# The transposes of two RMSNorms take the raw block, with weights and 1/rms applied later, and the expert sums and gathers are re-timed

## The edit

TensorE transposes `x` itself for both norms, without a wait for the norm. The norm's weights are applied by ScalarE as it copies the transposed block out of PSUM, as columns `g1T` and now also `g2T` (one more small load, and one more transpose in each layer). 1/rms of the first norm is applied as the projection's results are copied out, and as half of it in the tanh of the gates; 1/rms of the second multiplies the expert scores in the exponential of their softmax. VectorE no longer writes `hn` in the first norm; in the second it still does, for the dots, but after the transposes, and ScalarE takes both transposed halves before it squares the block. Constants move: LEAD 5 to 6, SUM_AT 14 to 12, the gelu's tanh one tick earlier and the expert weights two ticks earlier; the key scores of unit 1 come right after their query; of the last 12 sums of the kernel four go to VectorE.

```diff
@@ -33,8 +33,8 @@
...
 DVE_ROWS = (2, 5, 8, 11, 14)
-LEAD = 5
-SUM_AT = 14
+LEAD = 6
+SUM_AT = 12
 GELU_C, GELU_S = 0.044715, 0.7978845608028654
@@ -107,7 +107,9 @@
...
 def by_vector(n):
-    return n // (TOPK * PH) < STEPS - 1 and n % TOPK in DVE_ROWS
+    if n // (TOPK * PH) < STEPS - 1:
+        return n % TOPK in DVE_ROWS
+    return n >= TOPK * UNITS - 12 and n % 3 == 0
 
@@ -163,6 +165,7 @@
...
 FIRST = TK["q"][0][15] + 1 - TICKS
+SECOND = TK["q"][1][15] + 1 - TICKS
 EARLY = 10
...
@@ -251,12 +255,14 @@
...
         rl = sb("rl", [P, HEADS])
-        stat = sb("stat", [P, 8])
+        stat = sb("stat", [P, 12])
+        r1, half_r1 = stat[:, 5:6], stat[:, 6:7]
         eps = sb("eps", [P, 1])
...
         g1T = sb("g1T", [P, 8])
+        g2T = sb("g2T", [P, 8])
         subT = sb("subT", [P, DEPTH, PK, P])
@@ -485,12 +491,14 @@
...
                     sp.dma_start(rawg[:, :], gains[l].rearrange("(k c) -> k c", c=P)).then_inc(n_landed, 16)
+                    sp.dma_start(rawg2[:, :], norm2_g[l].rearrange("(k c) -> k c", c=P)).then_inc(n_landed, 16)
                     small_params(sp, l)
...
                 sp.dma_start(rawg[:, :], gains[0].rearrange("(k c) -> k c", c=P)).then_inc(n_landed, 16)
+                sp.dma_start(rawg2[:, :], norm2_g[0].rearrange("(k c) -> k c", c=P)).then_inc(n_landed, 16)
                 for s in range(STEPS):
@@ -765,14 +773,18 @@
...
                     if b == 0:
-                        pe.wait_ge(n_landed, 16 * (l + 1))
+                        pe.wait_ge(n_landed, 32 * (l + 1))
                         aux_free("gain1")
-                        tp(paux[:, 0:8], rawg[:, :], ident[0:8, 0:8]).then_inc(aux_full, 1)
+                        tp(paux[:, 0:8], rawg[:, :], ident[0:8, 0:8])
+                        tp(paux[:, 8:16], rawg2[:, :], ident[0:8, 0:8]).then_inc(aux_full, 1)
                     yield TK["hT0"]
-                    pe.wait_ge(h_done, 2 * s + 1)
-                    turn("hT0", [hn[:, b, k * P:(k + 1) * P] for k in range(4)])
+                    if s < NB:
+                        pe.wait_ge(x_landed[b], 16)
+                    else:
+                        pe.wait_ge(x_done, s - NB + 1)
+                    turn("hT0", [x[:, b, k * P:(k + 1) * P] for k in range(4)])
                     yield TK["hT1"]
-                    turn("hT1", [hn[:, b, k * P:(k + 1) * P] for k in range(4, 8)])
+                    turn("hT1", [x[:, b, k * P:(k + 1) * P] for k in range(4, 8)])
                     yield TK["small"][0][0]
@@ -800,11 +812,11 @@
...
                     yield from chunk(L_OUT, J_OUT, TK["out"])
-                    yield T_NORM2 + 2
-                    pe.wait_ge(h_done, 2 * s + 2)
-                    turn("h2T0", [hn[:, b, k * P:(k + 1) * P] for k in range(4)])
-                    yield T_NORM2 + 4
-                    turn("h2T1", [hn[:, b, k * P:(k + 1) * P] for k in range(4, 8)])
+                    yield T_NORM2 - 1
+                    pe.wait_ge(pmm_dve, dve_jobs(JOBS * s + J_OUT + 1))
+                    turn("h2T0", [x[:, b, k * P:(k + 1) * P] for k in range(4)])
+                    yield T_NORM2 + 1
+                    turn("h2T1", [x[:, b, k * P:(k + 1) * P] for k in range(4, 8)])
                     for hd in range(PH):
@@ -853,7 +865,9 @@
...
                         key_scores(0)
-                    if -1 <= g < UNITS - 2 and j == KEYS_AT:
+                    if tick == SECOND:
+                        key_scores(1)
+                    if 0 <= g < UNITS - 2 and j == KEYS_AT:
                         key_scores(g + 2)
@@ -892,11 +906,12 @@
...
                                     dst = value[:, b, at + lo - a0:at + hi - a0]
-                                last = A(dst, src[:, lo - c0:hi - c0], ACT.Copy)
+                                last = A(dst, src[:, lo - c0:hi - c0], ACT.Copy, scale=r1)
                         return last
...
                         act.wait_ge(pmm_full, JOBS * s + j + 1)
+                        act.wait_ge(h_done, 2 * s + 1)
                         copy_cols(pmm[:, j % 2, :], 512 * j, 512 * j + 512).then_inc(pmm_act, 1)
@@ -911,7 +926,7 @@
...
                                 A(gate[:, 512 * half:512 * half + 512], pmm[:, j % 2, :], ACT.Tanh,
-                                  scale=0.5).then_inc(pmm_act, 1)
+                                  scale=half_r1).then_inc(pmm_act, 1)
 
@@ -1040,7 +1055,8 @@
...
                         full("gain1")
-                        A(g1T[:, :], paux[:, 0:8], ACT.Copy).then_inc(aux_done, 1)
+                        A(g1T[:, :], paux[:, 0:8], ACT.Copy)
+                        A(g2T[:, :], paux[:, 8:16], ACT.Copy).then_inc(aux_done, 1)
                     yield TK["square"]
@@ -1083,12 +1099,11 @@
...
                     yield T_NORM2
+                    take_h("h2T0", 0, g2T)
+                    yield T_NORM2 + 2
+                    take_h("h2T1", 1, g2T)
                     act.wait_ge(pmm_dve, dve_jobs(JOBS * s + J_OUT + 1))
                     deviation(s, b, 0)
-                    yield T_NORM2 + 3
-                    take_h("h2T0", 0)
-                    yield T_NORM2 + 5
-                    take_h("h2T1", 1)
                     for hd in range(PH):
@@ -1116,14 +1131,16 @@
...
                     act.wait_ge(top_done, g + 1)
-                    A(sexp[:, g % 2, :], sdiff[:, g % 2, :], ACT.Exp, accum_out=sl[:, g % 2, :]).then_inc(sexp_done, 1)
+                    act.wait_ge(h_done, 2 * (g // PH) + 2)
+                    r2 = stat[:, 8 + (g // PH) % 2:9 + (g // PH) % 2]
+                    A(sexp[:, g % 2, :], sdiff[:, g % 2, :], ACT.Exp, scale=r2, accum_out=sl[:, g % 2, :]).then_inc(sexp_done, 1)
 
...
                     g, j = tick // 32, tick % 32
-                    if 0 <= g < UNITS and j % 8 == 1 and j > 8:
+                    if 0 <= g < UNITS and j % 8 == 0 and j >= 8:
                         gelu_tanh(g, j // 8 - 1)
-                    if 1 <= g <= UNITS and j == 1:
+                    if 1 <= g <= UNITS and j == 0:
                         gelu_tanh(g - 1, 3)
@@ -1427,8 +1444,8 @@
...
                     dve.wait_ge(std_done, 2 * s + 1)
-                    chain(V.reciprocal(stat[:, 4:5], stat[:, 2:3]))
-                    TS(hn[:, b, :], x[:, b, :], stat[:, 4:5], None, ALU.mult).then_inc(h_done, 1)
+                    chain(V.reciprocal(r1, stat[:, 2:3]))
+                    TS(half_r1, r1, 0.5, None, ALU.mult).then_inc(h_done, 1)
                     E0 = TK["small"][0][15]
@@ -1466,11 +1483,12 @@
...
                         TT(xs, pmm[:, n % 2, :], xs, ALU.add).then_inc(pmm_dve, 1)
-                    yield T_NORM2 + 1
+                    yield T_NORM2 + 3
                     dve.wait_ge(std_done, 2 * s + 2)
                     dve.wait_ge(g_landed, 16 * (s + 1))
-                    chain(V.reciprocal(stat[:, 4:5], stat[:, 2:3]))
-                    STT(hn[:, b, :], x[:, b, :], stat[:, 4:5], gain, ALU.mult, ALU.mult).then_inc(h_done, 1)
+                    r2 = stat[:, 8 + s % 2:9 + s % 2]
+                    chain(V.reciprocal(r2, stat[:, 2:3]))
+                    STT(hn[:, b, :], x[:, b, :], r2, gain, ALU.mult, ALU.mult).then_inc(h_done, 1)
                     dve.wait_ge(h_done, 2 * s + 2)
@@ -1591,9 +1609,9 @@
...
                         gelu_argument(g, j // 8)
-                    if 0 <= g < UNITS and j % 8 == 3 and j > 8:
+                    if 0 <= g < UNITS and j % 8 == 1 and j > 8:
                         weights(g, j // 8 - 1)
-                    if 1 <= g <= UNITS and j == 3:
+                    if 1 <= g <= UNITS and j == 1:
                         weights(g - 1, 3)
```

More of the change, by code:

```diff
@@ L234, in hybrid_decoder @@
         rawg = rope_o[0:8, 768:896]
+        rawg2 = rope_o[0:8, 896:1024]
         rope_t = sb("rope_t", [P, 512])
```

## What the kernel has to compute

```python
def rms_norm(x, g):
    xf = x.astype(jnp.float32)
    y = xf * lax.rsqrt(jnp.mean(xf * xf, axis=-1, keepdims=True) + NORM_EPS)
    return (y * g.astype(jnp.float32)).astype(x.dtype)

for l in range(DEPTH):
    h = rms_norm(x, norm1_g[l])
    proj = h @ w_in[l]
    ...
    gates = jax.nn.sigmoid(mg).reshape(B, S, N_BRANCHES, D)
    merged = (gates[:, :, 0] * (o_fox @ w_br_fox[l])
    ...
    x = x + merged @ w_out[l]
    h2 = rms_norm(x, norm2_g[l])
    x = x + peer_ffn(h2, peer_w_q[l], peer_sub_keys[l], peer_u[l], peer_v[l])
return rms_norm(x, final_g)

# peer_ffn, a block xb of 128 tokens
q = (xb @ w_q).reshape(PEER_BLOCK, PEER_HEADS, 2, PEER_D_KEY // 2)
s = jnp.einsum('thpd,pnd->thpn', q, sub_keys).astype(jnp.float32)
...
g = jax.nn.softmax(top_s, axis=-1)
act = jax.nn.gelu(jnp.einsum('td,thkd->thk', xb, u[expert]))
return jnp.einsum('thk,thkd->td', (g * act.astype(jnp.float32)).astype(x.dtype), v[expert])
```

## Where the time went without the edit

| what | value |
|---|---|
| median of 3 runs | 1945.43 us (1944.39 to 1954.56) |
| the profiled execution | 1947.65 us, its span 1945.9 us |
| busy: TensorE, VectorE, ScalarE, GpSimd | 82%, 70%, 20%, 59% of the span |
| DMA | 740.25 MB, mean 380 GB/s |
| chain that ended last | PE 37%, DMA 27%, DVE 18%, issue 10%, POOL 6%, ACT 2% |
| VectorE waiting for rows of `u` | 254.9 us in 200 waits |
| TensorE waiting for rows of `v` (PE, PEld) | 77.1 and 205.2 us |

### One profiled run, no edit

How to read it: one execution, slowest core, us unless ns; L and a number is a source line. 1 busy time by engine, 2 the same in 40 slices (tenths; PEclk the granted TensorE clock), 3 DMA queues, 4 the chain that set the end, 5 groups by cost and what they waited for, 6 DMA issues and landing times.

```text
span 1945.9 us, 19701 instructions
## 1 busy us (share of the span) xinstructions
PE 1599.4 (82%) x5142; PEld 785.3 (40%) x5142; DVE 1354.0 (70%) x3704; ACT 381.1 (20%) x1192; POOL 1140.7 (59%) x1085
## 2 busy tenths in 40 slices
PE   7998688899896768898887669899978777777776
PEld 3553634454353423444435343345434443222222
DVE  1431477878777776787866777787877687777753
ACT  2321121322120121132212112132212112111111
POOL 2000266565657777555666776656656777777773
PEclk9999889899998989999998889999998998999999
DMA  9667599999999999999999999999999999999996
GB/s 352 226 197 252 219 413 411 407 404 370 413 411 388 410 400 399 410 408 411 381 412 390 407 411 411 387 403 412 400 411 410 389 375 412 409 409 409 409 409 260
DMA packets 211848, 740.25 MB, mean 380 GB/s; under 512 B 21800, under 2 KB 34692, under 8 KB 211736
## 3 DMA queue, kind: packets, MB, share of 16 engines
q0 software_dynamic: 147984, 537.42, 69.8%
q1 hardware_dynamic: 63752, 201.56, 27.0%
HBM read 737.85 MB, written 1.05 MB: 380 GB/s over the span
## 4 chain that ended last, share of the span: by engine, by line
PE 37%; DMA 27%; DVE 18%; issue 10%; POOL 6%; ACT 2%; POOLq 0%; DVEq 0%; SPq 0%; ACTq 0%
DMA rows<-in_peer_u_dram,gidx 24%; PE acc L844 13%; PE pmm L562 12%; POOL rows L1160 6%; DVE rows L1550 6%; PE pmm L822 5%; DVE x L1576 3%; PE pmm L598 1%; PE psc L622 1%; DMA rows<-in_peer_v_dram,gidx 1%; PE paux L550 1%; PE ppo L646 1%; PE ppo L637 1%; DMA wring<-in_peer_w_q_dram 1%; DMA wring<-in_w_in_dram 1%
## 5 line engine op out<-in xcount | busy, mean ns | idle before, releaser
L844 PE MATMUL acc<-rows,diag 128*128 128x512 f32 x1568 | 797.2, 643 | 235.1 <-ACT diag L1115 145.7
L1160 POOL DMA_INDIRECT rows<-in_peer_u_dram,gidx x512 | 555.9, 1086 | 380.6 <-DVE x L1576 184.6
L1160 POOL DMA_INDIRECT rows<-in_peer_v_dram,gidx x512 | 558.9, 1092 | 208.0 <-issue 145.5
L1550 DVE CUSTOM_DVE_ANT_0 rows<-rows,hn 128x1024 f32<-128x1024 f32 x388 | 474.6, 1224 | 179.4 <-DMA rows<-in_peer_u_dram,gidx 172.6
L844 PEld LDWEIGHTS acc<-rows,diag 128*128 128x128 f32 x1568 | 297.1, 203 | 640.8 <-issue 418.9
L562 PE MATMUL pmm<-wring,hT 128*128 128x512 f32 x1024 | 506.1, 615 | 13.2 <-DMA wring<-in_w_in_dram 9.8
L562 PEld LDWEIGHTS pmm<-wring,hT 128*128 128x128 f32 x1024 | 191.6, 199 | 208.0 <-issue 188.9
L1115 ACT ACTIVATE diag<-ident,wv 128x128 f32<-128x128 f32 x392 | 145.8, 392 | 343.6 <-DVE wv L1569 340.7
L1550 DVE CUSTOM_DVE_ANT_0 rows<-rows,pmm 128x1024 f32<-128x1024 f32 x124 | 151.4, 1221 | 84.0 <-DMA rows<-in_peer_u_dram,gidx 82.2
L1576 DVE SCALAR_TENSOR_TENSOR x<-rows,wv,x 128x1024 f32<-128x1024 f32 x120 | 154.3, 1286 | 0.1
L822 PEld LDWEIGHTS pmm<-hT,wring 128*128 128x128 f32 x1024 | 126.1, 199 | 31.3 <-issue 16.9
(11 more groups left out here) (249 smaller groups left out, 1215.9 us busy)
## 6 DMA issues: line engine op xcount, KB each, us to landing
wring<-in_w_in_dram SPq DMA_DIRECT2D x96, 1024.0 KB, 9.5
wring<-in_peer_w_q_dram SPq DMA_DIRECT2D x32, 1024.0 KB, 10.0
wring<-in_w_in_dram SPq DMA_DIRECT2D x16, 1040.0 KB, 9.3
wring<-in_w_out_dram SPq DMA_DIRECT2D x16, 1024.0 KB, 9.1
wring<-in_nsa_w_v_dram SPq DMA_DIRECT2D x8, 1024.0 KB, 30.8
rows<-in_peer_u_dram,gidx POOLq DMA_INDIRECT x512, 10.6
rows<-in_peer_v_dram,gidx POOLq DMA_INDIRECT x512, 10.7
w1k<-in_nsa_w_k_dram SPq DMA_DIRECT2D x2, 2048.0 KB, 22.2
```

The lines of the kernel that those rows point to most:

```text
L844: last = mmul(acc[:, half, :], diag[:, m % NDIAG, :], rows[:, n % ROWS, 512 * half:512 * half + 512], start=first, stop=True, skip_group_c ...
L1160: nc.gpsimd.indirect_dma_start(out=rows[:, n % ROWS, :], out_offset=None, in_=table.rearrange("l e d -> (l e) d"), in_offset=bass.Indirect ...
L1550: V.tensor_tensor_reduce(out=rows[:, r, :], in0=rows[:, r, :], in1=h, scale=1.0, scalar=0.0, op0=ALU.mult, op1=ALU.add, accum_out=actv[:, ...
```

## Timing with the edit

The edit hardly moved the run time (-0.43%).

The kernel after takes 1940.81 us (median of 11 runs, 1937.03 to 1943.34) against 1947.71 us before (11 runs, 1944.39 to 1954.56). The ratio of the two is 0.9957, with a 95% interval of 0.9947 to 0.9967: 8.4 us of 1947.7 gone, which is faster, but by less than 0.5%. The profiled execution took 1941.52 us, with a span of 1939.7 us.

What follows compares the result with a forecast made beforehand. From the sixth slice on the kernel was taken as bound by what DMA moves. Start 2 + 3.3, extra row 1.3, tail 4.2 and dips 3 sum to about 13.8 us, giving 1932 us, range 1920 to 1943 us.

Steps and rivals of the forecast that it cites:

- the likeliest case: Whole kernel: faster by over 0.5%, given a chance of 0.64.
- The start: Step 0, before gathers flow: TensorE need not wait for the normed block, saving 2 us and 3.3 us at its norms.
- One more row of `u` fetched ahead in the ramp: Ramp: 0.5 MB more fetched while VectorE stands still, 1.3 us gained at 410 GB/s.
- The tail: Kernel's end: VectorE takes two of the last six rows, rows 506 and 507 go earlier; 3.5 to 5 us, counted as 4.2.
- The dips: Slices from the sixth on that fall short of 410 GB/s, worth some 29 us in total; 3 us of it gained.
- u leading by six: Stages between start and tail: u runs six ahead, one of the grounds for the 3 us.
- the fallen waits: Stages between start and tail: the second norm's wait on TensorE goes, one of the grounds for the 3 us.
- The rival: Between start and tail: VectorE and TensorE wait, buffers free late, dips widen by over 20 us, about 1955 us; slower has 0.08.

## Afterwards

### Why the prediction was right in the start and wrong in the middle

The forecast was 1932 us, 13.8 us below the 1945.4 us then known for the kernel before. Measured are 1940.81 us, 8.4 us below by the ratio of 0.9957 to the kernel before. The time lies in the range of 1920 to 1943 us, but the likeliest case, a gain over 0.5%, did not come. All ratios here are to the kernel before, their microseconds are (1 - ratio) x 1947.7, and their 95% intervals reach 2 to 3 us to either side. "The new norms" are the change to the two norms, "the new timing" all the rest: LEAD and SUM_AT, the ticks of the gelu and the weights, the early key scores of unit 1 and the last sums shared with VectorE.

**The main cause.** The largest part of the gain is made in the ramp of step 0, before the gathers flow: the transposes no longer wait for the norm, so that the first gather is issued 5.3 us earlier (205.28 instead of 210.62 us with the new norms alone). With the new order in step 0 only, and the old waits, order and constants everywhere else, the kernel took 1942.4 us, a ratio of 0.9971 or 5.6 us. Sharing the last sums with VectorE brings a further 2.6 to 3.5 us: without it the kernel after took 1943.36 us. These two sum to 8.2 to 9.1 us, close to the 8.4 us measured. That the rest comes out near nothing is a balance of parts with either sign, and not all were separated. The two halves of the change do not simply add: the new norms alone, in all steps, gained 1.8 us and the new timing alone 0.6 us. Most of what is missing there is a loss that the new order brings in steps 1 to 3 with the old timing, and not with the new.

**The start, 2 us at the first norm and 3.3 us at the second: right.** The projection began 1.8 us earlier. In the three traces in which the clock took nearly the same course as in the one before (0.86 to 0.90 from 80 to 90 us against 0.83, and 0.94 from 150 to 180 us in all), the first query began 4.9 to 5.5 us earlier, at 187.5 to 188.2 instead of 193.0 us. The run with step 0 alone measured 5.6 us. That the DMA-bound stretch behind then keeps the whole shift is not shown: the kernel after and the same kernel with the last sums unshared had their fourth dots (the first after VectorE's long stall in the ramp) 3.5 us apart and their last dots at the same time.

**One more row of `u` fetched ahead in the ramp, 1.3 us gained: wrong.** The ramp lost about 3 us instead. From the first query to the fourth dot it took 51.4 to 52.3 us in three traces with the old timing and 55.0 to 55.3 us in five with the new one. The prediction counted the gathers, and not what they compete with. The stall ends when the last four queries are done, and their weights now left 0.8 us behind the first gather instead of 0.3 us ahead of it. The wait of TensorE for them on the chain grew from 14.9 to 16.2 us with the old norms and the new timing. It was as long (16.5 us) with one row of `u` less ahead, so the sixth row is not what lengthens it. The early key scores of unit 1, which delay the release of the weights' slots by 1.1 us, are the only other part of the new timing that acts before the fourth dot, and so the likely cause. They were not run alone.

**The tail, 4.2 us: right in kind, somewhat too large.** Two rows fewer on TensorE measured 2.6 us by the medians and 3.5 us by the ratios. In the traces the time from last dot to last addition was 13.1 us before, 11.8 us in the kernel after, and 10.7 us in two other kernels with the shared sums. The sums now follow only six experts behind their dots, and in these traces they wait for rows of `v` that have not landed.

**The dips, 3 us for u leading by six and for the fallen waits: wrong.** The prediction put all slices that fall short of 410 GB/s at 29 us (the six that it names make 20 us of that). After the change the same sum is 32 us. From the fourth to the last dot it took 1678.9 us before and 1680.1 us after. Two terms stood behind the 3 us, and neither shows.

- The fallen waits of TensorE in steps 1 to 3 brought nothing that shows: with the old order put back there the kernel took 1940.34 us, as the kernel after. With the old timing the new order even costs 3.9 us: the new norms in all steps had a ratio of 0.9991, in step 0 alone 0.9971. Why the new timing hides this cost stays open.
- LEAD 6 is a loss. The kernel after with LEAD 5 took 1935.25 us, a ratio of 0.9937, 3.9 us better by the ratios, with all of its six runs below the median of the kernel after. `u` runs LEAD experts ahead of the dot and the sum SUM_AT / 2 behind it. Before, that was 5 + 7, after 6 + 6, both the whole of the 12 buffers. GpSimd issues in order, so a gather of `u` that waits for a buffer holds back the gather of `v` behind it. It waited for freed buffers for 232 us before and 236 us after. With 5 + 6 one buffer is to spare, and it waited 42 us. The prediction read "u leads by six" as a gain, where the two constants only moved the waiting from VectorE for `u` (254.9 to 171.7 us) to TensorE for `v` (77.1 to 243.4 us). That the spare buffer, and not something else in LEAD 5, is the cause rests on these waits and on one kernel, and is not shown beyond that.

**The rival** in the prediction, VectorE waiting for ScalarE and TensorE for `v`, so that the dips widen by over 20 us, came true in its waits only, and there mainly for TensorE. It waited 166 us more for `v`, and VectorE's wait for the gelu's tanh grew from 5.6 to 15.2 us, but the stretch from fourth to last dot grew by 1.2 us only.

The Trainium skill, page "DMA: Bandwidth & Descriptors", section "Where 436 GB/s comes from", puts the ceiling of the 16 ports at 435.2 GB/s, and for transfers from HBM names a limit of about 358 GB/s per core. The trace of this kernel, on one core of its chip, stands at 409 to 414 GB/s in its fullest slices, so here the first figure is the nearer one and the second does not bind.

### What to carry to other kernels

Where gathers share a ring of buffers and one engine issues them in order, add up lead and distance before moving either. Here, with the sum equal to the whole ring, a shift from one to the other only renamed the waits, and one buffer to spare was worth more (3.9 us) than one more row ahead. Of the gain made ahead of the DMA-bound stretch most reached the end in one kernel (5.6 us, new order in step 0 alone) and little in another (1.8 us, in all steps), so measure the whole kernel and not the ramp. Waits removed inside that stretch brought nothing that shows. Test the parts of a combined change by themselves: this one held a part, LEAD 6, that cost about as much as its second best part brought. And profile the same program twice before reading a difference of a few us from a pair of traces.

### What the runs showed of the hardware

TensorE comes to the first queries after a stretch with little work, and the clock falls there. The stretches of the kernel after (window in us, its length, busy time and instructions of PE, PEld, DVE, ACT and POOL, granted clock, DMA share, GB/s):

```profile
184.00:191.00 7.00, 6.73 (x32) 6.54 (x32) 1.45 (x2) 2.76 (x5) 0.00 (x0) 0.56 0.00 2
193.00:199.00 6.00, 5.53 (x50) 5.34 (x49) 5.03 (x26) 0.38 (x1) 0.00 (x0) 1.00 0.00 0
```

The granted clock was 0.56 of 2.4 GHz in the first, close to the lower level of 1.2 GHz, after TensorE had done little but eight short transposes since the output product. In the second it was 1.00, after the query matmuls. The Trainium skill, page "TensorE: Matmul & The Clock Gate", section "What's actually happening", has the slow clock as the default that activity releases, and the trace agrees.

How long the slow level lasts there differs by execution. The first 32 query records took 6.77 us in this trace (granted clock 0.54 over them), 5.46 us in the trace of the same program with the last sums unshared (0.69), and 5.32 us before the change (0.70). So the 1.4 us more than before belong to this execution and are no cost of the change.

Elsewhere too the clock makes executions differ where the program does not. The output product of step 0 took 14.0 us in the trace of the kernel after (granted clock 1.00 from 150 to 180 us) and 15.7 us in that of the kernel with the last sums unshared (0.94), as in the one before (0.94). From 80 to 90 us the granted clock was 1.00 in the first and 0.89 in the second. The first transpose of the second norm came at 180.19 us in the one and at 183.79 us in the other.
